# Eight-core encoder layer: a new order of the attention stage, of the slots' refills, of the first loads and of the gate's last units

## The edit

- Loads: unit 0 comes by one DMA, not four column blocks. The attention norm's weights are the first request on ScalarE's queue. The angle columns come in four requests of 64 rows, after key step 3.
- The order in which slots come free is written out as a list (`freed`), and the slots are given out by it; a slot of raw_last comes free with the last transposed probabilities, the other with the product.
- Band stage: global scores come right behind the keys' transposes after band step 2, the probabilities' transposes after steps 3 and 4, both products after step 4. Out units 0 to 3 follow step 4, and 4 to 7 follow steps 5 to 8 one by one; before, 0 to 3 followed steps 12 to 15, and 4 to 7 lay among the windowed heads' work. Halves of the band steps get four places, not three. The scores' scale goes into the queries, and the maximum and its factor become one minimum reduction.
- Gate: three column parts (512, 256, 256 per half). The last four units are loaded as slabs without the last part, then those four last parts. The final norm's sum has three parts; the product with the final gain is VectorE's, beside that sum, and TensorE runs eight matmuls on zeros before it.

```diff
-OUT_EARLY = 4
+OUT_BEHIND = {4: (0, 1, 2, 3), 5: (4,), 6: (5,), 7: (6,), 8: (7,)}
 ATTENTION_DONE = U_OUT + 8
-GLOBAL_DONE = U_KVB + 1.85
-
-
-BAND_STEPS = {U_KVB + 0.8: 7, U_OUT - 0.5: 13}
-
-
-def turn_of(u):
-
-    return U_OUT + OUT_EARLY - 1.5 if u == U_OUT - 1 else U_KVB - 0.5 if u == KV_UNITS[KT // GROUPS - 1] else u
+FREED_EARLY = (7, 13)
...
+def freed():
+
+    order = []
+    for b in range(XB):
+        own = [("u", q_unit(n)) for n in range(GROUPS * b, GROUPS * (b + 1))]
+        order += [("u", 5 * b), ("x", b)] + own if b < XB - 1 else [("x", b)] + own + [("u", 5 * b)]
+    for k in range(KT):
+        if k % GROUPS == GROUPS - 1:
+            order.append(("u", kv_unit(KT + k)))
+        if k + 1 in FREED_EARLY:
+            order.append(("kv", KT + k + 1))
+        if k == 4:
+            order += [("probs", 0), ("pv", 0)]
+        order += [("u", U_OUT + n) for n in OUT_BEHIND.get(k, ())]
+    return order + [("u", u) for u in range(U_OUT + sum(map(len, OUT_BEHIND.values())), UNITS)]
...
+    turn = {token: n for n, token in enumerate(freed())}
+    last = dict.fromkeys(NEAR) | dict(zip(LATE, [("kv", KT + n) for n in FREED_EARLY] + 3 * [("u", U_OUT - 1)]))
+    last |= dict(zip(LAST, (("probs", 0), ("pv", 0))))
...
-        n = min((n for n in last if last[n] < u), key=lambda n: (turn_of(last[n]), n))
-        before[u] = None if last[n] == -2 else ("pv", 0) if last[n] == GLOBAL_DONE else ("kv", KT + BAND_STEPS[last[n]]) if last[n] in BAND_STEPS else ("x", n) if last[n] % 1 else ("u", last[n])
+        n = min(last, key=lambda n: (turn.get(last[n], -1), n))
+        assert turn.get(last[n], -1) < turn["u", u]
+        before[u], last[n] = last[n], ("u", u)
...
+BAND_W = 2 * BAND
+BAND_AT = (2 * SEQ, 2 * SEQ + BAND_W, 2 * SEQ + 2 * BAND_W, 0)
+BAND_FREE = (KT - X_RING + 1, KT - 1, KT - 1, KT)
 WARM_UP = 8
+WARM_TAIL = 8
...
+GATE_COLS, B_GATE, SLABS = ((0, COLS), (COLS, 3 * COLS // 2), (3 * COLS // 2, FOLD)), (6, 7, 3), 4
...
+        def x_entry(s):
+
+            return s % X_RING * 2 * SEQ if s < KT else BAND_AT[(s - KT) % len(BAND_AT)]
...
+                                 (prob_tr, NA) if kind == "probs" else (kv_step, n) if kind == "kv" else used(n)))
...
-            for i in range(GROUPS):
-                sp.dma_start(raw_of(0)[:, cols(i)], weights[0, :, cols(i)]).then_inc(first_w_in[i], 16)
+            sp.dma_start(raw_of(0), weights[0]).then_inc(first_w_in, 16)
...
-            sp.wait_ge(*used(BEFORE[UNITS - 1][1]))
-            for b in (0, 2, 1, 3):
-                sp.dma_start(raw_of(UNITS - 1)[:, cols(b)], weights[UNITS - 1, :, cols(b)]).then_inc(last_in[b], 16)
+            def load_columns(u, first, end, done):
+                from_, to = (t.rearrange("p (s c) -> p s c", s=2)[:, :, first:end] for t in (weights[u], raw_of(u)))
+                sp.dma_start(to, from_).then_inc(done, 16)
+
+            cut = GATE_COLS[2][0]
+            for n in range(SLABS):
+                u = UNITS - SLABS + n
+                sp.wait_ge(*used(BEFORE[u][1]))
+                load_columns(u, 0, cut, slab_in[n])
+            for n in range(SLABS):
+                load_columns(UNITS - SLABS + n, cut, FOLD, last_in[n])
...
-            pool.wait_ge(h_added, 6)
-            pool.wait_ge(gain_wide, 4)
-            pool.tensor_tensor(y[:, COLS:FOLD], h[:, COLS:FOLD], final_gain[:, COLS:FOLD], ALU.mult).then_inc(f_gained, 1)
...
-            pe.wait_ge(consts_in["bias_parts"], 32)
-            pe.matmul(bank[0:HEADS, B_Q[0], :], table[:, :], onehot[:, :], start=True, stop=True).then_inc(bias_mm, 1)
...
                 if k == 2:
                     transpose_ka()
-                if k == 3:
                     for i in range(NA):
                         scores(i)
-                if k == 5:
+                if k == 3:
                     transpose_probs(0)
                     transpose_probs(1)
-                if k == 7:
+                if k == 4:
                     transpose_probs(2)
                     transpose_probs(3)
-                if k == 8:
                     apply_probs(0)
-                if k == 10:
                     apply_probs(1)
-                if k >= KT - OUT_EARLY:
-                    out_unit(k - KT + OUT_EARLY)
-
-
-            out_unit(4)
+                for n in OUT_BEHIND.get(k, ()):
+                    out_unit(n)
+
+
             transpose_kb()
...
             for i in range(NA, NT):
                 scores(i)
-            out_unit(6)
-            out_unit(7)
             transpose_probs(4)
...
+            def gate_part(k, c, start, stop):
+                first, end = GATE_COLS[c]
+                for s in range(2):
+                    last = pe.matmul(bank[rows(s), B_GATE[c], 0:end - first], act_a[:, k, :],
+                                     raw_of(U_GATE + k)[:, s * FOLD + first:s * FOLD + end], start=start, stop=stop)
+                return last
+
+            for k in range(KT - SLABS):
                 if k % (FB // 2) == 0:
                     pe.wait_ge(m_ready, 3 + (k >= FB // 2))
-                unit(U_GATE + k, B_UP, act_a[:, k, :], k == 0, False)
+                pe.wait_ge(slot_in[SLOT[U_GATE + k]], FILL[U_GATE + k])
+                for c in range(3):
+                    last = gate_part(k, c, k == 0, False)
+                last.then_inc(unit_used, 1)
                 if k == FB // 2:
                     norm_sum(N_GATE, 3)
-            for b in (0, 2, 1, 3):
-                pe.wait_ge(last_in[b], 16)
-                last = pe.matmul(bank[rows(b // 2), B_UP[b % 2], :], act_a[:, KT - 1, :], raw_of(UNITS - 1)[:, cols(b)], start=False, stop=True)
-                if b >= 2:
-                    last.then_inc(gate_mm, 1)
-            norm_sum(N_FINAL, 5)
+            for n in range(SLABS):
+                pe.wait_ge(slab_in[n], 16)
+                for c in range(2):
+                    last = gate_part(KT - SLABS + n, c, False, n == SLABS - 1)
+                    if n == SLABS - 1:
+                        last.then_inc(gate_mm, 1)
+            for n in range(SLABS):
+                pe.wait_ge(last_in[n], 16)
+                last = gate_part(KT - SLABS + n, 2, False, n == SLABS - 1)
+            last.then_inc(gate_mm, 1)
+            keep_warm(WARM_TAIL)
+            norm_sum(N_FINAL, 3 + len(GATE_COLS))
...
+                k, at_ = s % KT, x_entry(s)
+                if s >= KT:
+                    act.wait_ge(kv_step, BAND_FREE[k] if k < len(BAND_AT) else s - len(BAND_AT) + 1)
+                elif s >= X_RING:
...
+            act.dma_start(norm_g[:, 0, :], attn_norm_g).then_inc(consts_in["attn_g"], 16)
             act.dma_start(ident[:, :], c_ident).then_inc(consts_in["ident"], 16)
+            act.wait_ge(zeros_ready, 1)
+            act.activation(warm[:, 0:1], zeros[:, 0:1], ACT.Square)
...
-            for i, angles in enumerate((c_cos, c_sin)):
-                by_column = bass.AP(tensor=angles.tensor, offset=HD // 2, ap=[[0, 2], [HD, P // 2], [1, HD // 2]])
-                act.dma_start(rope_col[:, i, :], by_column).then_inc(consts_in["rope_col"], 16)
-            act.wait_ge(consts_in["ident"], 16)
...
+            def load_columns_of_angles():
+                for i, angles in enumerate((c_cos, c_sin)):
+                    by_column = bass.AP(tensor=angles.tensor, offset=HD // 2, ap=[[HD, TOK], [1, HD // 2]])
+                    for s in range(2):
+                        act.dma_start(rope_col[rows(s), i, :], by_column).then_inc(consts_in["rope_col"], 16)
...
             exp(0)
             exp(1)
             normalise(0)
-            halves_of(KT + 6)
             normalise(1)
             exp(2)
             exp(3)
-            halves_of(KT + 7)
             normalise(2)
             normalise(3)
             probs_out(0)
-            halves_of(KT + 8)
-            halves_of(KT + 9)
+            halves_of(KT + 5)
             probs_out(2)
-            halves_of(KT + 10)
-            halves_of(KT + 11)
+            halves_of(KT + 6)
             heads_out(0)
-            halves_of(KT + 12)
             heads_out(1)
-            halves_of(KT + 13)
-            halves_of(KT + 14)
-            halves_of(KT + 15)
+            for s in range(KT + 7, 2 * KT):
+                halves_of(s)
 
             act.wait_ge(kv_step, 2 * KT)
             for j in range(BT):
...
+            def square_part(c):
+                first, end = GATE_COLS[c]
+                act.wait_ge(h_added, 4 + c + 1)
+                act.activation(junk[:, first:end], h[:, first:end], ACT.Square, scale=D ** -0.5,
+                               accum_out=sumsq[:, N_FINAL, c:c + 1]).then_inc(h_squared, 1)
+
+            gate_out(0)
+            gate_out(1)
+            square_part(0)
+            gate_out(2)
+            square_part(1)
+            square_part(2)
...
                               q_rstd[:, :].unsqueeze(2).to_broadcast([TOK, HEADS, HD]), ALU.mult).then_inc(q_ready, 1)
             halves_of(KT)
             halves_of(KT + 1)
```

(94 more changed lines are left out.)

66 lines of the change are left out of this document (32 added, 34 removed).

## What the kernel has to compute

```python
u = rmsnorm(h, attn_norm_g); qa, ka, va, qb, kb, vb = split(u @ w_in)
oa = global_axial_attention(rope(rmsnorm(qa)), rope(rmsnorm(ka)), va)   # 8 heads, 2 kv heads
ob = window_sink_attention(qb, kb, vb, rel_bias_table, sink)            # 8 heads, 2 kv heads
h = h + concat([oa, ob]) @ w_out                                        # 2048 x 2048
h = h + square(relu(rmsnorm(h) @ w_up)) @ w_down                        # 2048 x 8192, 8192 x 2048
e = rmsnorm(p @ ple_w)
h = h + sigmoid(rmsnorm(h) @ w_gate) * e                                # 2048 x 2048
out = rmsnorm(h, final_norm_g)
```

## The kernel as it stood

| what | value |
|---|---|
| time, median of 3 (lowest to highest) | 621.59 us (621.04 to 624.91) |
| the profiled execution's own time | 621.79 us |
| its span on the slowest core (core 2) | 620.0 us |
| spans of the eight cores | 613.9 to 620.0 us |
| TensorE busy / weight loads of TensorE | 483.1 us (78%) / 195.7 us (32%) |
| VectorE / ScalarE / GpSimd busy | 91.4 / 91.2 / 18.4 us |
| read from HBM | 200.22 MB, 324 GB/s over the span |
| mean granted TensorE clock of the cores | 0.947 to 0.956 |

### Its profile

The page is one execution under the profiler, slowest core; times in us unless marked ns, Lnnn a source line. Parts: engine busy times, 40 slices in busy tenths (PEclk is TensorE's granted clock), DMA queues, the critical chain, the costliest instruction groups (busy, mean ns, idle before and its releaser), DMA issues.

```text
span 620.0 us, 4966 instructions; the slowest of 8 cores (613.9 to 620.0 us)
## 1 busy us (share of the span) xinstructions
PE 483.1 (78%) x2034; PEld 195.7 (32%) x2034; DVE 91.4 (15%) x192; ACT 91.2 (15%) x219; POOL 18.4 (3%) x26
## 2 busy tenths in 40 slices
PE   6999999999999999966666666675676667676663
PEld 2755737686453333311121111121111112112111
DVE  1333337853411000100000000000000000001002
ACT  2324435662320011000010000010000001001002
POOL 0003011110000000000000000000000000000001
PEclk9888888889988989999999999999999999989998
DMA  8999999966999999999999999999999999999993
GB/s 237 337 346 332 337 345 343 314 185 208 330 345 346 346 348 320 336 350 348 343 345 323 348 344 346 345 337 318 355 347 347 347 329 330 354 344 348 348 310 114
DMA packets 31906, 201.08 MB, mean 324 GB/s; under 512 B 4242, under 2 KB 4952, under 8 KB 8332
## 3 DMA queue, kind: packets, MB, share of 16 engines
q1 hardware_dynamic: 31032, 200.28, 95.4%
q10 hardware_dynamic: 852, 0.49, 0.3%
HBM read 200.22 MB, written 0.54 MB: 324 GB/s over the span
## 4 chain that ended last, share of the span: by engine, by line
DMA 60%; PE 36%; DVE 2%; POOL 0%; ACT 0%; issue 0%; ACTq 0%; POOLq 0%; DVEq 0%
DMA raw<-in_weights 37%; PE bank L437 17%; DMA raw_late<-in_weights 16%; DMA raw_last<-in_weights 5%; PE bank L465 4%; PE bank L468 4%; PE bank L471 4%; DMA norm_g<-in_attn_norm_g 2%; PE bank L449 1%; PE bank L607 1%; PE bank L580 1%; PE bank L679 1%; PE bank L476 1%; PE bank L475 1%; PE bank L591 0%
## 5 line engine op out<-in xcount | busy, mean ns | idle before, releaser
L437 PE MATMUL bank<-raw,act_a 128*64 128x512 f32 x432 | 104.6, 613 | 45.4 <-DMA raw<-in_weights 44.9
L437 PE MATMUL bank<-raw,act_b 128*64 128x512 f32 x424 | 103.5, 619 | 27.3 <-DMA raw<-in_weights 26.6
L437 PEld LDWEIGHTS bank<-raw,act_a 128*64 128x64 f32 x432 | 27.8, 138 | 119.6 <-DMA raw<-in_weights 75.9
L437 PEld LDWEIGHTS bank<-raw,act_b 128*64 128x64 f32 x424 | 28.0, 139 | 95.2 <-issue 50.4
L437 PE MATMUL bank<-raw_late,act_a 128*64 128x512 f32 x152 | 37.1, 609 | 15.5 <-DMA raw_late<-in_weights 15.5
L437 PE MATMUL bank<-raw_late,act_b 128*64 128x512 f32 x152 | 38.2, 634 | 13.0 <-DMA raw_late<-in_weights 12.7
L1188 DVE TENSOR_SCALAR y<-bank,rstd 128x512 f32<-128x512 f32 x4 | 3.0, 750 | 279.8 <-PE bank L437 279.8
L938 ACT ACTIVATE y<-bank,rstd 128x512 f32<-128x512 f32 x4 | 2.8, 688 | 280.9 <-PE bank L437 280.9
L465 PE MATMUL bank<-w_hi,xs 128*128 128x512 f32 x96 | 32.9, 455 | 1.7 <-DVE ka_tok L1062 0.9
L437 PE MATMUL bank<-raw,xt 128*64 128x512 f32 x128 | 31.7, 652 | 0.0
L468 PE MATMUL bank<-w_lo,xs 128*128 128x512 f32 x96 | 30.1, 426 | 0.5 <-DVE w_lo L989 0.5
(11 more groups left out here) (165 smaller groups left out, 305.1 us busy)
## 6 DMA issues: line engine op xcount, KB each, us to landing
raw<-in_weights SPq DMA_DIRECT2D x130, 1024.0 KB, 32.0
raw_late<-in_weights SPq DMA_DIRECT2D x38, 1024.0 KB, 32.5
raw_last<-in_weights SPq DMA_DIRECT2D x16, 1024.0 KB, 32.6
raw<-in_x SPq DMA_DIRECT2D x4, 1024.0 KB, 17.3
raw<-in_weights SPq DMA_DIRECT2D x4, 256.0 KB, 10.1
raw_late<-in_weights SPq DMA_DIRECT2D x4, 256.0 KB, 28.8
bias<-bias_scratch SPq DMA_DIRECT2D x4, 160.0 KB, 6.3
out<-y ACTq DMA_DIRECT2D x2, 128.0 KB, 2.7
```

The lines of the kernel that those rows point to most:

```text
L437: last = pe.matmul(bank[rows(b // 2), banks[b % 2], :], act, raw_of(u)[:, cols(b)], start=start, stop=stop)
```

## Timing with the edit

Run time stayed within half a per cent, down by 0.38%.

| | kernel before | changed kernel |
|---|---|---|
| first comparison, median of 19 runs each | 622.11 us | 620.2 us |
| lowest, highest | 620.73, 630.24 | 616.46, 634.57 |
| ratio of the two, 95% interval | | 0.9962 (0.9944 to 0.9979) |
| a later comparison, median | 617.6 us | 617.64 us |
| its ratio, 95% interval | | 1.0006 (0.9988 to 1.0024) |

The change made the kernel 0.4% faster in the first comparison and moved nothing in the later one. 613.0 us was predicted, with 607.5 to 618.0 as the range.

What follows compares the result with a forecast made beforehand. The prediction took the weight stream to bound the kernel: 621.6 us less 6.5 (hole at 116 to 148 us), 1.5 (start) and 0.5 (tail) gave 613.1 us. Predicted 613.0 us, range 607.5 to 618.0.

Steps and rivals of the forecast that it cites:

- The stream of weights bounds the kernel: 220 to 600 us: DMA share 1.00 at 341 GB/s, TensorE busy 262 of 380 us; time is won only where the stream stalls, thins or has ended.
- The two slots of the global heads: Band stage: one slot freed with the transposed probabilities, another with the product, six band steps earlier, at about 127 and 131 us.
- The eight out units: After the global heads' product: eight releases at some 2 us each, 133 to 147 us, nearly the pace of one megabyte in 3 us.
- 13.6 us of missing stream at 116 to 148 us: Large hole at 196 against 341 GB/s; 6 to 7 us of it estimated to be left, 6.5 us won.
- that costs only where it starves slots: Band stage: TensorE waits for exponentials and key copies no longer covered; over 100 us of later slack, no cost given.
- 8.0 us of stream won, the start included: The stream's gains: 6.5 us from the hole at 116 to 148 us and 1.5 us from the start.
- strongest way to the other side: After 166 us the uncovered band heads' chain holds back slots, opening an equally large hole, and one-kilobyte last pieces slow the stream: 623 us.
- Band unit 0: Band stage: this unit comes free some 2 us later, because the scores now stand before its last step.
- The start: First 10 us, 155 GB/s, 5.5 us short of the pace: one whole load for unit 0 and fewer small packets may give 1.5 us.
- the early norm weights: At the start: they let TensorE begin sooner, which alone wins nothing.
- The tail: Last sigmoid to end of last scale, 5.4 us: half-width last pieces cut about 1.5 us, warm matmuls give back 1 or more; net 0.5.
- The eight matmuls on zeros: Queued before the final norm's sum, about 0.49 us each: they outlast the vector work and give back 1 us or more.

## Review

### Why the prediction was wrong

**The main cause.** In the first comparison, 622.1 us before and 620.2 us after, the new order did bring the weight stream forward where it stood still before, by 1.9 MB or 5.6 us at 180 us (mean of four cores), but 0.2 MB or 0.6 us was left of it at 220 us: out units (units of the output projection) had been moved away from the windowed heads' chain of transposes, scores, softmax and products, and the loads behind that chain now came late. On a second chip, with TensorE near full clock, there was no hole to fill in the first place, and both kernels took 617.6 us (ratio 1.0006, 0.9988 to 1.0024).

**What was right.** The stream of weights bounds the kernel: from 220 to 560 us it draws 337 to 342 GB/s on every core in every trace, while TensorE has idle time. The Trainium skill (HBM Reference, Specifications) gives about 358 GB/s for each core of a pair; the measured 341 is what counts here. The two slots of the global heads are refilled at 126 to 133 us (forecast 127 and 131), against 140 to 144 before. The eight out units were forecast to release theirs from 133 to 147 us; on core 0 they ran from 131.5 to 156.5 us, as a band step stands between each two of the last four. That cost nothing by itself: the stream stood at a share of 0.98 to 1.00 from 130 to 186 us.

**The step that failed first: 13.6 us of missing stream at 116 to 148 us, of which 6.5 us would be won.** It was sized from one core of one execution, and taken as a property of the kernel. (By its own terms, 6 to 7 us left of 13.6, it would have been 6.6 to 7.6 us.)

- It is a property of how late TensorE is. In the profiled execution TensorE's granted clock was 0.87 from 10 to 100 us on that core. In a later execution of the kernel before two cores were at 0.81 from 112 to 148 us and six at 1.00: the two streamed 126 and 127 GB/s at 130 to 148 us, the six 305 to 337 GB/s. There the kernel before has no hole, so the changed order has nothing to fill: on cores near full clock both had moved 72 MB by 220 us. The changed kernel depends on lateness in the same way: in its profiled execution two cores at 0.81 in that stretch had moved 63.7 and 65.8 MB, two at 1.00 71.0 and 73.3 MB. Adding matrix work ahead of the band steps, which leaves the clock as it is and makes the first band unit come free some 12 us later, brought the holes back and cost 7 to 8 us per core. So a refilled slot is worth only as much as TensorE is late.
- Even for late cores the hole was overstated. The core chosen moved 196 GB/s, core 0 of the same execution 225. And 3 us of the 13.6 are missing near full clock as well: on such a core the stretch runs at a share of 0.97 with 308 GB/s (32 x (1 - 308/341) = 3.1 us). 1227 of its 2340 packets are under 2 KB, and at 124 to 128 us it moved 250 GB/s at a full share; so small packets, the bias rows' among them, are the likely reason, not tested alone.

**The second failure, and the larger one in the first comparison: "that costs only where it starves slots" was left without a number, and it does starve them.** The forecast had 8.0 us of stream won, the start included; on the four cores 5.6 us were won by 180 us, and 5.0 of these were lost again by 220 us.

- Out units 4 to 7, moved ahead, no longer cover the windowed heads' chain; on core 0 out unit 8 began at 187.6 us instead of 177.9, no load was issued from 172.7 to 189.6 us, and the stream fell to 191 GB/s from 186 to 192 us. This hole holds 1.0 of the 1.7 MB lost; the other 0.6 MB were lost at a full share and a lower rate behind it, unexplained. The prediction had named this hole as its strongest way to the other side, with 623 us; it came, but smaller.
- Band unit 0, the first unit of keys and values of the windowed heads, was to come free some 2 us later. It came 6.2 us later on core 0, and the stream fell to a share of 0.64 to 0.70 at 112 to 130 us, against 0.76 to 0.87 before. The scores now ahead of its last step hold it for 3.6 us. With the identity matrix asked first again, and TensorE near full clock, it was still free only at 113.9 to 116.3 us, against 109.8 to 110.9 in the kernel before on another chip. Where TensorE was made late, it was 127.2 to 129.5 against 121.3 to 124.2 us, and the stream's share at 112 to 130 us was 0.63 to 0.73 on the changed kernel's eight cores.
- With out units 4 to 7 put back, a core at a clock of 0.83 from 100 to 190 us kept a share of 0.99. That this makes the kernel faster where TensorE is late was not shown: on the chip of that run the stream was full in every variant (0.9982, 0.9957 to 1.0007), and with TensorE forced late the four units put back and the identity first gave nothing beside the changed order (1.0110 and 1.0106), because the hole before 130 us remained.

**The start: 1.5 us forecast, 0.6 us seen at 112 us.** The first 10 us did move more (192 against 140 GB/s on core 0), but by 112 us the lead was 0.2 MB (0.6 us), and it was gone by 130 us. And the early norm weights did not start TensorE sooner: the identity, now asked second, at 1.24 us, beside SyncE's 1 MB load of 1.25 us, landed 10.0 to 12.2 us after its request instead of 3.5 to 6.7, and transposes began 2.9 to 4.7 us later. Asked first again beside the same load it landed after 3.8 to 6.3 us. The Trainium skill (DMA: Bandwidth & Descriptors, Issuing engines are not separate DMA queues) says that requests of all engines run on the same 16 DMA engines and interleave; the trace fits that, since the request on ScalarE's queue, made 0.5 us later and so beside the load on SyncE's, took 6 us longer, but no run separates the load from the 8 KB of norm weights asked ahead of it. The 4 us at the start were 1.8 us at the first band unit, by the run with the identity first against one without, and that kernel took 1.0001 (0.9970 to 1.0032) of the kernel before, on a chip where the stream was full.

**The tail: 0.5 us forecast, about nothing measured.** From the end of the last gate matmul to the first request of the output it is 5.6 us on all four cores of the changed kernel and 5.3 to 5.9 us before. The eight matmuls on zeros ahead of the last sum were to give back 1 us or more. Without them the sum began 0.7 us earlier. On cores where the granted clock stayed up it took 0.83 us as before, so they cost 0.7 us; on two of eight it fell to 0.50 and the sum took 1.44 us, so they cost 0.1 us. The kernel without them took 618.0 us against 617.6, not resolved.

**What stays open** is what the 0.4% of the first comparison is made of: 0.2 MB is 0.6 us, the medians differ by 1.9 us, and the execution of the changed kernel that was read is one of nineteen, with cores 0 to 3 some 3 us slower than in most others. That out units missing from the windowed heads' chain make the late hole is read from the queue and TensorE's waits; no run put them back under the same lateness of the clock.

### What to carry to other kernels

A hole in a stream that waits for compute is sized on all cores and, where it can be had, at a low and at the full granted clock, before anything is built on it: here the worst core's hole was mostly lateness. When released buffers are moved ahead, count bytes moved by a time behind the last place where compute could hold the stream, not in the hole that was filled; independent work taken out of a later chain can open the next hole there. Work put ahead of the step that releases a buffer is priced on that buffer: here 3.6 us of scores. And an early small request that everything waits for belongs ahead of the first large load, on any queue: here that was worth 4 us at the start, though no time in the end.

### What the runs showed of the hardware

- In one execution cores 0 and 1 ran with TensorE at a granted clock of 0.81 from 112 to 148 us, while cores 2 and 3 of the same die had 1.00, doing the same work on other tokens; the two low cores ended 13 to 14 us later. 0.81 is neither of the two levels, 1.2 and 2.4 GHz. The Trainium skill (TensorE: Matmul & The Clock Gate, Seeing it yourself) tells of a limiter that takes a whole die to 13/16 (0.81) when three of its cores run dense matmuls; the number agrees, but here it held for two cores of a die and not for the others, with all eight at the same work, and the measurement decides. In another execution it was cores 4 and 5 at 0.81 and 6 and 7 at 1.00 over the same stretch.
- The mean clock differs between sets of runs: over all cores it was 0.956 in the sixteen executions behind the changed kernel's first ratio, and 0.974 in its ten of the later comparison, where the kernel took 617.6 us and not 620.2. That the clock alone makes this difference is not shown, as the chips differ too.
- Six small passes of TensorE behind 2.6 us of idle time took 0.83 us on five cores, 0.91 on one and 1.44 us at a granted clock of 0.50 on two; behind eight matmuls on zeros they took 0.83 us on all eight. The same idle time does not lower the clock on every core.
